# Softmax reciprocals and the attention norm's root as powers on GpSimd, rowsum matmuls in groups of four, and the work around them re-placed

### What does this kernel compute?

```python
# differential attention, 4 heads, qk width 64, value width 128
p = jax.nn.softmax(s1, axis=-1) - lam * jax.nn.softmax(s2, axis=-1)
o = einsum(p, v)
o = rms_norm(o, subln_g) * (1.0 - lam_init)
# convolution group: 31 taps over 256 channels, then a norm in groups of 64 channels
z = a * sigmoid(gate)
z = conv_general_dilated(z, conv_w, padding=15, feature_group_count=256) + conv_b
yc = silu((z - mean) * rsqrt(var + EPS) * ln_g + ln_b) @ w_pw2
# both layers
mod = silu(c) @ w_ada[l] + b_ada[l]
x = x + g1 * (concat([o, fourier, yc]) @ w_out[l])
x = x + g2 * ((silu(h @ w1) * (h @ w3)) @ w2)
return rms_norm(x, final_g)
```

### What was edited?

- **Reciprocals.** VectorE copies the softmax sums out of PSUM. GpSimd then raises them to the power -1 in place. The trip through DRAM stays.
- **Roots.** VectorE writes mean + eps from PSUM (128x512), and GpSimd raises it to the power -0.5 over all 128x512 elements. ScalarE has no part in it, and no root goes through DRAM in either layer. LAST of the first layer comes 26 steps after TAKE where it came after 22.
- **Sums.** The rowsum matmuls are issued when four steps are open, or two when no value matmuls were issued in this step.
- **Taps.** The context's taps leave GpSimd. The second of VectorE's two segments grows from 1024 to 1295 columns in the first layer.
- **Modulation.** Two pieces share a PSUM bank, so copies and turns are half as many and each twice as wide.
- **The end.** The final norm's sums are issued earlier. The scaling of the four last tiles is divided: VectorE takes 0, 0, 4 and 5 of the 8 blocks as before, and the others are done by ScalarE (gain) and GpSimd (product). The last tile is stored in four parts, not two.
- **Smaller moves.** Three of the Fourier products come first in the mixing stage. The shifts of the last norm before the FFN are done between its first activations. The first group's w1 is loaded after its w3 and w2.

```diff
-            fits = (SLOT - cost - TURN_COST) // SUM_COST
             held = open_sums[0][1] == 0 and tn and ki < 6 and open_sums[0][0] == tn
-            n = min(fits, len(open_sums), 4)
-            if n >= 2 and not held:
-                sums(n)
+            idle = out[-1][0] == "S"
+            if (len(open_sums) >= 4 or (idle and len(open_sums) >= 2)) and not held:
+                sums(min(4, len(open_sums)))
...
-SCALE_AT, NORM_AT, ROOT_AT, LAST_AT = (14, 11), (18, 15), (20, 17), (22, 26)
+SCALE_AT, NORM_AT, ROOT_AT, LAST_AT = (14, 11), (18, 15), (20, 17), (26, 26)
...
-    return [(0, 1024), (1024, 1024)]
+    return [(0, 1024), (1024, 1024 + (GAP + NC if l < DEPTH - 1 else 0))]
...
 # VectorE
+            def att_mean(arg):
+                n_t = n_tile(l, arg)
+                u = ps[("ss", l, arg)]
+                w.wait_ge(u.filled, u.full)
+                if n_t:
+                    w.wait_ge(p_rs.sem, p_rs.after(n_t - 1))
+                e.tensor_scalar(out=lnb, in0=u.ap, scalar1=1.0 / 128, scalar2=EPS, op0=ALU.mult, op1=ALU.add).then_inc(u.emptied, 1)
...
-                    e.reciprocal(out=Rcs[n_t % 2], in_=lsum.ap[:, 0:256]).then_inc(lsum.emptied, 1)
+                    e.tensor_copy(out=Rcs[n_t % 2], in_=lsum.ap[:, 0:256]).then_inc(lsum.emptied, 1)
...
 # ScalarE, attention
-                elif what == "ROOT":
-                    att_root(arg)
...
 # GpSimd
+            def reciprocals(tn):
+                n_t = n_tile(l, tn)
+                lsum = ps[("L", l, tn)]
+                w.wait_ge(lsum.emptied, lsum.after)
+                r = Rcs[n_t % 2]
+                e.tensor_tensor(out=r, in0=r, in1=powers[:, 0:1].to_broadcast([128, 256]), op=ALU.pow).then_inc(*p_rcp.one())
+            def root(tn):
+                n_t = n_tile(l, tn)
+                u = ps[("ss", l, tn)]
+                w.wait_ge(u.emptied, u.after)
+                if n_t:
+                    w.wait_ge(d_att.sem, d_att.after(n_t - 1))
+                e.tensor_tensor(out=rsb.rearrange("p a b -> p (a b)"), in0=lnb, in1=powers[:, 1:2].to_broadcast([128, 512]), op=ALU.pow).then_inc(*p_rs.one())
...
 # TensorE, modulation pieces 2b and 2b+1 in one bank
-                    ins = e.matmul(u.ap[32 * g:32 * g + 32, 0:128], lhsT=sc_bf[:, k, :], rhs=wa_buf(i)[:, k, g * 128:(g + 1) * 128], start=(k == 0), stop=(k == KD - 1), tile_position=(0, 32 * g))
+                    ins = e.matmul(u.ap[32 * g:32 * g + 32, 0:128], lhsT=sc_bf[:, k, 2:34] if first else sc_bf[:, k, 0:32], rhs=wa_buf(i)[:, k, g * 128:(g + 1) * 128], start=(first and k == 0), stop=(not first and k == KD - 1), tile_position=(0, 32 * g))
...
 # the end: ScalarE, then GpSimd
+            def last_gain(i):
+                for k in range(END_DVE[i], KD):
+                    e.activation(out=XR[i][:, k, :], in_=XR[i][:, k, :], func=AF.Copy, scale=vT[:, DEPTH * VROWS + k:DEPTH * VROWS + k + 1]).then_inc(*a_gain.one())
...
+        for i in range(len(LAT)):
+            w.wait_ge(a_rstd.sem, a_rstd.after(n_norm(DEPTH, 0, 0) + i))
+            for k in range(END_DVE[i], KD):
+                w.wait_ge(a_gain.sem, a_gain.after(n_pool(i, k)))
+                e.tensor_tensor(out=XR[i][:, k, :], in0=XR[i][:, k, :], in1=rstdF[i % 3], op=ALU.mult).then_inc(*p_y.one())
```

More of the change, by code:

```diff
@@ L131 @@
 TAPS_FIRST = (0, 1, 2, 3, 5, 8, 11)
[L132 to L138, removed]
+GAP = 15
 NWA = 3
 MODS0 = 4
-MOD_AT = ((6, 11), (6,))
+MOD_TILES = (0, 2, 4, 5, 7, 8, 11, 13, 14, 16)
+MOD_AT = (6, 9)
 P2_AT = ((), (), (), (), (), (0, 1), (2, 3), (4, 5, 6, 7))
@@ L145 @@
 NEXT_AT = ((0, 1, 2), (3, 4, 5), (6, 7))
+LATE_AT = ((0, 1), (2, 3, 4), (5, 6, 7), ())
+END_DVE = (0, 0, 4, 5)
 def att_order(l):
-    out, fifo, pend, mods, turns, taps, open_sums = [], [], [], 0, [], 0, []
+    out, fifo, pend, mods, taps, open_sums = [], [], [], 0, 0, []
     steps, tiles = att_steps(l), att_tiles(l)
-    half, last_half, ptaps = [], -9, 0
+    half, last_half = [], -9
     def emit(ev):
@@ L235, in att_order, with conv_segs @@
     return out
-def conv_segs():
-    return [(0, 1024), (1024, 1024)]
+def conv_segs(l):
+    return [(0, 1024), (1024, 1024 + (GAP + NC if l < DEPTH - 1 else 0))]
 def taps_dve(l):
-    return [(c, j, t0, W) for c in range(2) for j in range(CONV_K) for t0, W in conv_segs()]
-def taps_pool(l):
-    return [(c, j, N, NC) for j in range(CONV_K) for c in range(2)] if l < DEPTH - 1 else []
+    return [(c, j, t0, W) for c in range(2) for j in range(CONV_K) for t0, W in conv_segs(l)]
 def mix_order(l):
@@ L258, in mix_order @@
     out = []
+    early = (0, 2, 4)
+    out.extend(("AB", b) for b in early)
     for i in range(len(items) + 2):
@@ L261, in mix_order @@
             out.append(("MEAN", i))
-        if i < nab:
+        if i < nab and i not in early:
             out.append(("AB", i))
@@ L408, in build_program @@
     sqb = [AV(TA + 10240 + i * 1024, (512,), BF16) for i in range(2)]
[L409 to L413, removed]
+    rsb = AV(TA + 12288, (2, 256), F32)
+    lnb = AV(156960, (512,), F32)
+    accs = [AV(MIX_O + 18432 + c * (T + GAP) * 4, (T + GAP,), F32) for c in range(2)]
     AB = AV(0, (NBF + NCB, 512), BF16)
@@ L432, in build_program @@
     sqF = [AV(FW_O + i * 8192, (KD, 512), BF16) for i in range(2)]
-    rstdF, logF = [AV(T5 + i * 4096, (512,), F32) for i in range(2)], AV(T5 + 2048, (512,), F32)
+    rstdF, logF = [AV(T5 + i * 2048, (512,), F32) for i in (0, 2, 3)], AV(T5 + 2048, (512,), F32)
     def wa_buf(i):
@@ L538, in cen @@
         t0, W = TILES[ti]
+        if t0 >= N:
+            t0 += GAP
         return accs[c][:, t0:t0 + W]
@@ L558, in n_up, with n_dve, n_pool @@
         return (N_UP[0] if l else 0) + sum(gn for g0, gn in GROUPS[:gi]) * len(FT[l]) + i * GROUPS[gi][1] + jj
+    def n_dve(i, k):
+        return sum(END_DVE[:i]) + k
+    def n_pool(i, k):
+        return sum(KD - d for d in END_DVE[:i]) + k - END_DVE[i]
     def ffn_order(l):
@@ L577, in mod_piece @@
         def mod_piece(i, bank):
-            u = ps.open(("mod", i), bank)
+            first = i % 2 == 0
+            if first:
+                ps.open(("mod", i // 2), bank)
+            u = ps[("mod", i // 2)]
             w.wait_ge(a_silu_c.sem, a_silu_c.after(0))
@@ L611, in _ @@
         w.wait_ge(ld_cmatf.sem, ld_cmatf.after(0))
-        for i in range(MODS0):
-            mod_piece(i, bank1())
-            if i == 2:
+        for b in range(MODS0 // 2):
+            bank = bank1()
+            mod_piece(2 * b, bank)
+            if b:
                 norm_sum(0, 0, 0, sq1, bank1())
-            if i:
-                mod_turn(i - 1, bank1())
-        mod_turn(MODS0 - 1, bank1())
+            mod_piece(2 * b + 1, bank)
+            mod_turn(b, bank1())
         for l in range(DEPTH):
@@ L751, in att_norm @@
                 sq = sqb[n_tile(l, tn) % 2]
[L752 to L757, removed]
+                e.matmul(u.ap, lhsT=ones_bf, rhs=sq, start=True, stop=True).then_inc(u.filled, 1)
             for what, arg in att_order(l):
@@ L951, in ffn_up, with last_sum @@
                         ins.then_inc(u.filled, 1)
+            def last_sum(i):
+                u = ps.open(("fnorm", i), up_t[0] % 4)
+                up_t[0] += 1
+                if i < len(LAT) - 1:
+                    w.wait_ge(a_square.sem, a_square.after(n_norm(DEPTH, 0, 0) + i))
+                w.wait_ge(u.emptied, u.before)
+                for k in range(KD):
+                    if i == len(LAT) - 1:
+                        w.wait_ge(a_square_end.sem, a_square_end.after(k))
+                    ins = e.matmul(u.ap, lhsT=ones_bf, rhs=sqF[i % 2][:, k, :], start=(k == 0), stop=(k == KD - 1))
+                ins.then_inc(u.filled, 1)
             def ffn_down(gi, i):
@@ L961, in ffn_down @@
                 for m in range(KD):
+                    if last and m == 5 and gi == len(GROUPS) - 1 and i == len(LAT) - 1:
+                        last_sum(i - 1)
                     u = ps.open(("down", l, gi, i, m), 4 + dn_t[0] % 4)
@@ L967, in ffn_down @@
                     ins.then_inc(u.filled, 1)
[L969 to L976, removed]
             for up, down in ffn_order(l):
@@ L985, in _ @@
                     up_t[0] += 1
+                if last and up and up[0] == len(GROUPS) - 1 and up[1] >= 2:
+                    last_sum(up[1] - 2)
                 if down:
                     ffn_down(*down)
-                    if last and down[0] == len(GROUPS) - 1 and down[1]:
-                        last_sum(down[1] - 1)
             if last:
@@ L1029, in _ @@
         w.wait_ge(ld_sc.sem, ld_sc.after(0))
-        e.activation(out=sc_bf[:, :, 0:2], in_=sc_f[:], func=AF.Silu).then_inc(*a_silu_c.one())
+        e.activation(out=sc_bf[:, :, 2:4], in_=sc_f[:], func=AF.Silu).then_inc(*a_silu_c.one())
         nev = [0]
@@ L1139, in _ @@
             for what, arg in mix_order(l):
-                if what == "ROOT":
-                    att_root(arg)
-                elif what == "AB" and arg % 2 == 0:
```

(122 more changed lines are left out.)

142 lines of the change are left out of this document (53 added, 89 removed).

### What does the profiler show before the change?

How to read it: one execution, slowest core, us unless ns; L and a number is a source line. 1 busy time by engine, 2 the same in 40 slices (tenths; PEclk the granted TensorE clock), 3 DMA queues, 4 the chain that set the end, 5 groups by cost and what they waited for, 6 DMA issues and landing times.

```text
span 2277.8 us, 41778 instructions; the slowest of 8 cores (2269.4 to 2277.8 us)
## 1 busy us (share of the span) xinstructions
PE 2101.1 (92%) x15154; PEld 972.4 (43%) x15154; DVE 1299.2 (57%) x1706; ACT 1081.5 (47%) x1405; POOL 328.9 (14%) x315
## 2 busy tenths in 40 slices
PE   1899888889799999999998999999989899999996
PEld 1345334333344545455444444333334344444442
DVE  1454788887555434444445555888855444434447
ACT  2454888889565111111113658999965511111124
POOL 2232465560200000000001230000010000000000
PEclk8999999999899999999999999999999999999998
DMA  9810856442552130330357202111155213302203
GB/s 176 155 40 17 136 99 105 87 75 55 166 145 33 24 56 1 56 43 1 42 93 177 76 1 52 52 45 44 44 154 153 31 26 56 52 5 42 42 1 148
DMA packets 92613, 159.71 MB, mean 70 GB/s; under 512 B 4544, under 2 KB 73728, under 8 KB 87936
## 3 DMA queue, kind: packets, MB, share of 16 engines
q0 software_dynamic: 77456, 73.93, 23.1%
q1 hardware_dynamic: 14960, 83.10, 11.3%
HBM read 214.00 MB, written 16.95 MB: 101 GB/s over the span
## 4 chain that ended last, share of the span: by engine, by line
PE 69%; ACT 15%; issue 7%; DVE 6%; DMA 2%; POOL 1%; ACTq 0%; DVEq 0%; another core or an unknown queue 0%; POOLq 0%
PE ps L950 27%; PE ps L966 14%; ACT arena L1130 11%; PE ps L643 5%; PE ps L927 5%; PE ps L712 3%; PE ps L674 3%; PE ps L692 3%; PE ps L655 2%; DMA arena<-w_ada 2%; PE ps L666 1%; PE ps L606 1%; PE ps L744 1%; DVE arena L1452 1%; ACT arena L1026 1%
## 5 line engine op out<-in xcount | busy, mean ns | idle before, releaser
L950 PE MATMUL ps<-arena 128*128 128x512 bf16 (+1 forms) x3168 | 659.6, 369 | 10.7 <-ACT arena L1249 10.7
L1130 ACT ACTIVATE arena<-ps 128x1024 bf16<-128x1024 f32 x580 | 555.0, 1023 | 43.5 <-PE ps L692 38.0
L1249 ACT ACTIVATE arena<-ps 128x512 f32<-128x512 f32 (+1 forms) x198 | 113.0, 573 | 787.9 <-PE ps L950 787.8
L950 PEld LDWEIGHTS ps<-arena 128*128 128x128 bf16 x3168 | 310.7, 98 | 350.8 <-issue 18.4
L1548 DVE TENSOR_TENSOR arena<-ps,arena 128x512 bf16<-128x512 f32 (+1 forms) x198 | 130.7, 662 | 499.6 <-PE ps L950 478.2
L712 PE MATMUL ps<-arena 64*128 64x512 bf16 x2296 | 341.8, 382 | 6.0 <-DVE arena L1458 5.8
L966 PE MATMUL ps<-arena 128*128 128x512 bf16 (+1 forms) x1584 | 337.0, 370 | 8.3 <-DVE arena L1568 8.3
L1568 DVE SCALAR_TENSOR_TENSOR arena<-ps,s_modT,arena 128x512 f32<-128x512 f32 (+1 forms) x432 | 298.2, 718 | 39.4 <-PE ps L966 15.1
L1452 DVE SCALAR_TENSOR_TENSOR arena<-arena,s_vT 128x1024 f32<-128x1024 bf16 x240 | 307.5, 1329 | 0.0
L692 PE MATMUL ps<-arena 64*128 64x256 bf16 x2320 | 228.2, 275 | 42.8 <-ACT arena L1130 38.4
L966 PEld LDWEIGHTS ps<-arena 128*128 128x128 bf16 x1584 | 155.0, 98 | 181.2 <-issue 15.8
(11 more groups left out here) (124 smaller groups left out, 1663.0 us busy)
## 6 DMA issues: line engine op xcount, KB each, us to landing
arena<-w_ada POOLq DMA_DIRECT2D x24, 1024.0 KB, 11.2
arena<-w_ffn POOLq DMA_DIRECT2D x24, 1024.0 KB, 18.9
arena<-rcp SPq DMA_DIRECT2D x34, 512.0 KB, 4.1
arena<-xT SPq DMA_DIRECT2D x8, 2048.0 KB, 14.6
arena<-xs SPq DMA_DIRECT2D x7, 2048.0 KB, 12.4
arena<-w_in POOLq DMA_DIRECT2D x18, 512.0 KB, 37.5
arena<-w_ffn POOLq DMA_DIRECT2D x12, 768.0 KB, 15.4
arena<-dft SPq DMA_DIRECT2D x6, 1453.5 KB, 14.5
```

The lines of the kernel that those rows point to most:

```text
L950: ins = e.matmul(u.ap[:, 0:W], lhsT=wb[:, k, jj * 128:(jj + 1) * 128], rhs=h2T[:, k, t0:t0 + W], start=(k == 0), stop=(k == KD - 1))
L1130: e.activation(out=Ebufs[n_s % NE], in_=ps.pair(u.bank), func=AF.Exp, scale=0.125).then_inc(u.emptied, 1)
```

### How long did it take before?

| what | value |
|---|---|
| median of 3 runs | 2279.48 us |
| the profiled execution | 2279.38 us |
| span of its slowest core | 2277.8 us |
| TensorE (PE) busy | 2101.1 us, 92% |
| VectorE (DVE) busy | 1299.2 us, 57% |
| ScalarE (ACT) busy | 1081.5 us, 47% |
| GpSimd (POOL) busy | 328.9 us, 14% |
| ScalarE busy in 330 to 500 us (attention, first layer) | 147.91 of 170 us |
| ScalarE busy in 1450 to 1650 us (attention, second layer) | 196.24 of 200 us |
| PE busy in the last 78 us | 56.28 us |

### What was expected?

ScalarE's exponentials were taken to set the pace in both attention stages, alone in the second layer, with TensorE limiting in part in the first; 14 + 10 + 8 + 9 = 41 us gave 2238 us, range 2210 to 2282 us.

### Did it help?

The kernel went from 2278.85 us to 6260.55 us (medians). The ratio is 2.74, with a 95% interval of 2.7317 to 2.7554. The forecast was 2238 us, with a range of 2210 to 2282 us.

A forecast was written before the change was run, and what follows sets the result against it.

The forecast's parts named there:

- The other side: First layer's 128x512 power on GpSimd stalls VectorE every tile, 3 us lost in each of 34, about 2370 us; slower 0.15.
- The offload's gain in the first layer: First attention layer: two root activations leave ScalarE, 10.9 + 10.1 us; 14 us of the 21 counted as gain.
- The 8 us in the second layer: Second attention layer: the narrow root's logarithm and exponential leave ScalarE over 16 tiles, some 10 us; 8 us counted.
- Sums in fours and modulation in pairs: First attention layer: fewer, larger rowsum groups and halved modulation turns return about 10 us of 36.9 us of waits.
- The end: Final scaling: 9 of 24 blocks stay on VectorE, the rest beside it on ScalarE and GpSimd; about 9 us go.

The follow-up runs named there:

- the rest alone: The changed kernel with only the powers undone, reciprocals back on VectorE and roots back on ScalarE (second layer through DRAM); 2257.86 us, ratio 0.9909.

### Why was the prediction wrong?

**The main cause.** Raising to a power on GpSimd took 160 ns per column of 128 elements: 41.2 us for 128x256 (the softmax reciprocals) and 81.9 us for 128x512 (the norm's roots). Each of the 34 attention tiles does one of each, and both lie on the path. With only the operation of these two instructions changed to a product, and their constants with it, the kernel took 2253.37 us in place of 6260.55 us. No other part of the change made it slow: with the reciprocals back on VectorE and the roots back on ScalarE, and all the rest kept, it took 2257.86 us, against 2278.84 us before.

**The step that failed.** The sum had a gain for everything that leaves ScalarE and VectorE and no price for what arrives on GpSimd. The prediction said that no row shows that price, and still took it as small in the likeliest case. The other side was thought through with too small a number as well: it named a right mechanism, VectorE stalled in every tile at its last multiplication (LAST), which needs the root. But it put 3 us a tile on it and came to 2370 us. It was 117.9 us a tile. It also counted only the root: in the second layer VectorE waited a second time in each tile, for the reciprocals (663.1 us in all).

The profile before gave an anchor only for other operations (1272 ns for a 128x512 addition on GpSimd). The Trainium skill, GPSIMD Engine Reference, section "Elementwise — side-by-side cycle accounting", has GpSimd at 1.96 times VectorE's time for an addition of two tensors. The trace agrees roughly: the 128x512 products on GpSimd at the kernel's end took 1258 ns at the shortest, against 743 ns for such a block on VectorE, 1.7 times. The power is not of that kind: 81918 ns, where the product in its place took 1408 ns.

**Why slack didn't absorb it.** A tile has 18 steps, each with one exponential of about 1.02 us, and its two powers need 123 us. Together the powers are 4187 us, more than the whole kernel before, so no placement in the order could hide them. In the first layer GpSimd did the root of a tile behind the reciprocals of the next, so VectorE waited at LAST for both. In the second it did the root first, and VectorE waited for each power by itself. With the reciprocals alone as a power the kernel took 3544.05 us, with the root alone 4907.88 us; against the kernel with products that is 38.0 and 78.1 us a tile, which add up to nearly the whole 117.9.

**The offload's gain in the first layer, forecast as 14 us, was 5 us** even at a product's price: the stretch of exponentials was 324.4 us, against 329.5 us with the roots on ScalarE. That TensorE limits there in part was right, but it took back more of the 21 us of root activations than I allowed: the exponentials' waits for scores rose from 24.4 to 41.2 us.

**The 8 us in the second layer were none.** I read "246.5 us with 3.6 us idle" as ScalarE alone setting the pace. With the roots gone from ScalarE its exponentials took 285.6 us from first to last, against 284.8 us before, and 285.8 us with the roots on ScalarE and the rest of the change kept. Their waits for score matmuls rose from 4.3 to 12.5 us, about what the roots had taken. TensorE was busy for 271.55 of 285 us there before, and for 271.21 of 286 us after. A small idle time of one engine doesn't say that it alone limits, when the next engine has little room. What delayed TensorE's scores by those microseconds wasn't tried. One candidate shows in the traces: TensorE's value matmuls waited 5.0 us there for VectorE to take a tile's output, against 0.1 us with the roots on ScalarE.

**Sums in fours and modulation in pairs, forecast as 10 us, came to about that.** With the powers undone and the rest kept, the first layer's exponentials took 11 us less. The moved convolution taps are in that number too; the three weren't separated.

**The end, forecast as 9 us, gave about 3.** From the second layer's last Fourier products to the end the kernel with products took 555.8 us, against 559.2 us before. The step that missed is the count of the final scaling's 128x512 blocks on VectorE at their old price: 9 blocks took 13.11 us beside GpSimd, not the 6 us of 15.98 / 24 x 9. The Trainium skill, SBUF — State Buffer, section "Who interferes with whom", says that a VectorE instruction with two SBUF inputs contends with a GpSimd instruction that reads SBUF. The trace agrees, with 743 ns becoming 1745 ns.

**That the rest's total held is in part chance.** Sums and end were forecast at 19 us together, and with the powers undone 21 us came. But 6.4 of these lie between the two attention stages, where the forecast had no term, and the end gave 6 less than forecast. In the kernel with products even the end's 3 us were used up: the mixing stage behind the second attention took 55.6 us, against 51.9 us before. Why wasn't tried.

### What carries over to other kernels?

An operation that no row of the profile shows has no price. Run one instance of it, at its size, before planning its place: on GpSimd a product and a power of the same shape took 1.4 and 81.9 us. Before work is taken off the engine that seems to limit, look at how busy the next engine is in that stretch, for that can bound the gain. When elementwise work is divided between VectorE and GpSimd, count both at the durations they have side by side.

### What did the runs show of the hardware?

The power's cost went with the columns. In the changed kernel it was 41111 to 42049 ns for 256 columns with exponent -1, and 81908 to 81955 ns for 512 columns with exponent -0.5, over 34 tiles each. With the root alone as a power the latter went up to 83122 ns. Per column that is 160 to 164 ns with either exponent, whatever the tile's data.

A power on GpSimd slowed VectorE only at its start. The convolution's taps on VectorE have two inputs in SBUF, and GpSimd's powers and products read SBUF. A tap of 128x1024 took 1266 ns on average in the first layer of the rest alone, where GpSimd has nearly nothing to do:

```profile
L1472 DVE SCALAR_TENSOR_TENSOR arena<-arena,s_vT 128x1024 f32<-128x1024 bf16 x58 | 73.5, 1266 | 0.2 <-issue 0.2
```

Now the same tap right behind the start of the root, first in the kernel with only the root as a power (the power starts at 935.63 us), then in the kernel with products (the product starts at 389.62 us). The three numbers are min/median/max in ns:

```profile
L1442 DVE SCALAR_TENSOR_TENSOR arena<-arena,s_vT x1: 2066/2066/2066, 935.9 to 935.9; 128x1024 f32<-128x1024 bf16 x1
```

```profile
L1442 DVE SCALAR_TENSOR_TENSOR arena<-arena,s_vT x1: 2064/2064/2064, 389.9 to 389.9; 128x1024 f32<-128x1024 bf16 x1
```

So the start of a power costs a tap as much as a product does. Deeper inside a power the taps ran at their usual time. In the changed kernel one power of 42.05 us starts at 3479.42 us. The tap that starts at 3480.4 us took 1634 ns, and two later ones inside the same power took 1272 ns each:

```profile
L1442 DVE SCALAR_TENSOR_TENSOR arena<-arena,s_vT x2: 1272/1272/1272, 3481.9 to 3483.1; 128x1024 f32<-128x1024 bf16 x2
```

Over the changed kernel and the two kernels with one power each, 266 taps began more than 1.25 us behind the start of a power, and none was slowed: the longest took 1283 ns (128x1024) and 1565 ns (128x1295), against 1287 and 1567 ns in the rest alone.

The Trainium skill, SBUF — State Buffer, section "SBUF: two separate sides", has the shared pair of ports as an exclusive lock held for the whole instruction. For these powers the trace disagrees, since a lock of 42 us would have held the later taps back too; the measurement decides. What the traces would fit is a GpSimd instruction that holds the ports only while it reads its input, but no run tested that.
